# One transformer kernel: norms by running sums of squares, the first up units split early, and the recurrence's tiles in the order of their data

## The diff under test

- Three norms (post-mix, query input, before the second FFN): VectorE adds each squared tile to the one before, so that tiles 0 to 6 come to TensorE as one sum; two ones products take the place of eight.
- The first two up1 units are loaded a second time, into a buffer that the late modulation has left, and GpSimd splits them as soon as mixo1 has freed its halves.
- In rprep the key is worked on first, then the receptance, then the value; the key's sum stands inside the second unit and the bonus sum behind the third; the barrier between rlora and rprep is left out, and the first small products stand behind the first key unit.
- In the NSA stage four of the eight mean products come first, ahead of all units, in banks of their own.
- In the cross attention the keys' squares, sums, roots and products move from kv3 to the query units, ahead of the queries' own.

```diff
+        def split_first_up(pool):
+            for j in range(2):
+                pool.wait_ge(late_full[j], 16 * (ADA_LATE // 4 - EARLY + 1))
+                pool.wait_ge(unit_done, U0["mixo1"] + DT - 1 + j)
+                nc.gpsimd.tensor_tensor(WH[:, j, :], AW[:, j, :], ZERO[:, 0:1].to_broadcast([P, D]), ALU.add)\
+                    .then_inc(s_split, 1)
+                pool.wait_ge(s_split, 2 * (SPLIT0["up1"] + j) + 1)
+                nc.gpsimd.tensor_tensor(WL["up1"][j], AW[:, j, :], WH[:, j, :], ALU.subtract).then_inc(s_split, 1)
...
+        RUN0 = {POST_MIX: 0, "query_input": DT - 2, PRE_FFN2: 2 * (DT - 2)}
+        def dve_run(dve, norm, k, first, ready):
+            n = first + k
+            dve.wait_ge(*ready)
+            if k > 1:
+                dve.wait_ge(g_run, RUN0[norm] + k - 1)
+            nc.vector.tensor_tensor(SQ[:, n % 4, :], SQ[:, n % 4, :], SQ[:, (n - 1) % 4, :], ALU.add).then_inc(g_run, 1)
+        def pe_run_sum(pe, norm, first, bank, ready, done):
+            pe.wait_ge(g_run, RUN0[norm] + DT - 2)
+            nc.tensor.matmul(psum[bank][:, :], con("ones"), SQ[:, (first + DT - 2) % 4, :], start=True, stop=False)
+            pe.wait_ge(*ready)
+            nc.tensor.matmul(psum[bank][:, :], con("ones"), SQ[:, (first + DT - 1) % 4, :], start=False, stop=True)\
+                .then_inc(done, DT)
         def act_square(act, norm, k, src):
             n = SQUARES[norm] + k
-            if n >= 4:
+            if norm in RUN0:
+                if k >= 4:
+                    act.wait_ge(g_run, RUN0[norm] + k - 3)
+                elif n >= 4:
+                    act.wait_ge(g_sum, SQUARES[norm])
+            elif n >= 4:
                 act.wait_ge(g_sum, n - 3)
...
-                    pe_sum(pe, POST_MIX, j - 2, 7)
                 if j == 2:
                     pe.wait_ge(x_sq, 1)
                     for k in range(DT):
                         last = nc.tensor.matmul(psum[5][:, 0:N_MEM], con("ones"), MSQ[:, k, :], start=(k == 0),
                                                 stop=(k == DT - 1))
                     last.then_inc(x_sum, 1)
-            for k in (DT - 2, DT - 1):
-                pe_sum(pe, POST_MIX, k, 7)
+            pe_run_sum(pe, POST_MIX, SQUARES[POST_MIX], 7, (g_sq, SQUARES[POST_MIX] + DT), g_sum)
             pe.wait_ge(x_mn, DT)
...
             pe_kv(pe, 4)
-            pe_up(pe, "up1", 0, lambda k: pe_kv(pe, 5, k, k + 1))
+            def last_part(k):
+                pe_kv(pe, 5, k, k + 1)
+                if k == DT - 1:
+                    for u in (U0["up1"], U0["up1"] + 1):
+                        pe.wait_ge(w_full[u % W_SLOTS], 16 * (u // W_SLOTS + 1))
+            pe_up(pe, "up1", 0, last_part)
             pe.wait_ge(o_z, DT + 6)
...
+            act.wait_ge(s_late, ADA_LATE)
+            for j in range(2):
+                act.dma_start(AW[:, j, :], stream[AT_STREAM["up1"] + j]).then_inc(late_full[j], 16)
...
         UK = U0["rkv"]
+        KEY_SUM_AT = 4
         EH = float(np.exp(-0.5))
         def pe_rprep(pe):
-            pe.wait_ge(s_lora, 16)
-            def sums(j):
+            lora = BASE["rlora"]
+            def key_sum(j):
                 pe.wait_ge(e_sq, j + 1)
                 nc.tensor.matmul(psum[5][:, :], con("blk"), SQ[:, 0, :], start=True, stop=True).then_inc(e_ss, 1)
-                pe.wait_ge(e_rp, j + 1)
-                nc.tensor.matmul(psum[6][:, :], con("blk"), SQ[:, 1, :], start=True, stop=True).then_inc(e_bs, 1)
-            for j in range(DT):
+            def small(j):
                 if j:
                     pe.wait_ge(e_sig, 2 * j)
+                else:
+                    pe.wait_ge(s_lora, 16)
+                    pe.wait_ge(s_act, lora.act + 5)
                 nc.tensor.matmul(psum[3][:, :], LR[0:64, 0, j * P:(j + 1) * P], ZL[0:64, 0, :], start=True, stop=True)
                 nc.tensor.matmul(psum[4][:, :], LR[64:128, 0, j * P:(j + 1) * P], ZL[64:128, 0, :], start=True,
                                  stop=True).then_inc(e_log, 1)
+            for j in range(DT):
+                if j:
+                    small(j)
                 for q in range(3):
                     if j:
                         pe.wait_ge(e_shift, 3 * j - 2 + q)
-                    pe_unit(pe, "rkv", 0, 3 * j + q, 0, 0, h_tiles, psum[q][:, :], None).then_inc(unit_done, 1)
-                    if q == 0 and j:
-                        sums(j - 1)
-            sums(DT - 1)
+                    elif q == 0:
+                        pe.wait_ge(s_ev, lora.ev + 3)
+                    pe_unit(pe, "rkv", 0, 3 * j + q, 0, 0, h_tiles, psum[q][:, :], None,
+                            ready=(lambda k: key_sum(j) if k == KEY_SUM_AT else None) if q == 1 else None)\
+                        .then_inc(unit_done, 1)
+                    if j == q == 0:
+                        small(0)
+                pe.wait_ge(e_rp, j + 1)
+                nc.tensor.matmul(psum[6][:, :], con("blk"), SQ[:, 1, :], start=True, stop=True).then_inc(e_bs, 1)
         def act_rprep(act):
             sw, a, cs, ex, rt = TMP[0], TMP[1], TMP[2], TMP[3], TMP[4]
+            def kept(j, q, dst):
+                act.wait_ge(unit_done, UK + 3 * j + q + 1)
+                nc.scalar.activation(dst[:, j, :], psum[q][:, :], ACT.Copy, scale=OMU[:, 4 + 3 * j + q:5 + 3 * j + q])\
+                    .then_inc(e_keep, 1)
             for j in range(DT):
+                if j == 0:
+                    kept(j, 0, KT)
                 act.wait_ge(e_log, j + 1)
                 if j:
                     act.wait_ge(e_done, j)
                 nc.scalar.activation(sw, psum[3][:, :], ACT.Sigmoid, bias=prm("w0", j)).then_inc(e_sig, 1)
                 nc.scalar.activation(a, psum[4][:, :], ACT.Sigmoid, bias=prm("a0", j)).then_inc(e_sig, 1)
-                for q, dst in enumerate((KT, RT, RV)):
-                    act.wait_ge(unit_done, UK + 3 * j + q + 1)
-                    nc.scalar.activation(dst[:, j, :], psum[q][:, :], ACT.Copy, scale=OMU[:, 4 + 3 * j + q:5 + 3 * j + q])\
-                        .then_inc(e_keep, 1)
+                if j:
+                    kept(j, 0, KT)
                 act.wait_ge(e_kk, j + 1)
                 nc.scalar.activation(SQ[:, 0, :], TMP[5], ACT.Square).then_inc(e_sq, 1)
+                act.wait_ge(e_ss, j + 1)
+                nc.scalar.activation(TMP[7], psum[5][:, :], ACT.Sqrt).then_inc(e_root, 1)
                 act.wait_ge(e_scan, j + 1)
                 nc.scalar.activation(rt, cs, ACT.Exp, scale=-EH).then_inc(e_dec, 1)
                 nc.scalar.activation(ex, ex, ACT.Exp, scale=-EH).then_inc(e_dec, 1)
                 nc.scalar.activation(TMP[6], cs, ACT.Exp, scale=EH).then_inc(e_dec, 1)
-                act.wait_ge(e_ss, j + 1)
-                act.wait_ge(e_dec, 3 * j + 3)
-                nc.scalar.activation(cs, psum[5][:, :], ACT.Sqrt).then_inc(e_root, 1)
+                kept(j, 1, RT)
+                kept(j, 2, RV)
         def dve_rprep(dve, steps):
             V = nc.vector
-            sw, a, cs, ex, inc, kk, inv = TMP[0], TMP[1], TMP[2], TMP[3], TMP[4], TMP[5], TMP[6]
-            k2, nrm = sw, cs
+            sw, a, cs, ex, inc, kk, inv, nrm = TMP[0], TMP[1], TMP[2], TMP[3], TMP[4], TMP[5], TMP[6], TMP[7]
+            k2 = sw
+            def shifted(j, q, dst):
+                dve.wait_ge(e_keep, 3 * j + q + 1)
+                V.scalar_tensor_tensor(dst[:, 1:S], psum[q][:, 0:S - 1], prm("mu", 4 + 3 * j + q), dst[:, 1:S],
+                                       ALU.mult, ALU.add).then_inc(e_shift, 1)
+                dve.wait_ge(e_shift, 3 * j + q + 1)
             for j in range(DT):
                 k, r, v = KT[:, j, :], RT[:, j, :], RV[:, j, :]
-                for q, dst in enumerate((k, r, v)):
-                    dve.wait_ge(e_keep, 3 * j + q + 1)
-                    V.scalar_tensor_tensor(dst[:, 1:S], psum[q][:, 0:S - 1], prm("mu", 4 + 3 * j + q), dst[:, 1:S],
-                                           ALU.mult, ALU.add).then_inc(e_shift, 1)
-                dve.wait_ge(e_shift, 3 * j + 3)
+                shifted(j, 0, k)
                 V.tensor_scalar(kk, k, prm("kk", j), None, ALU.mult).then_inc(e_kk, 1)
                 dve.wait_ge(e_sig, 2 * j + 2)
...
                 dve.wait_ge(e_scan, j + 1)
                 steps.link(dve, V.tensor_scalar(k2, a, 1.0, prm("ka", j), ALU.subtract, ALU.mult))
                 steps.link(dve, V.scalar_tensor_tensor(k2, k2, 1.0, k, ALU.add, ALU.mult))
-                if j:
-                    dve.wait_ge(e_bs, j)
-                V.scalar_tensor_tensor(SQ[:, 1, :], r, prm("rk", j), k2, ALU.mult, ALU.mult).then_inc(e_rp, 1)
-                dve.wait_ge(e_dec, 3 * j + 3)
-                V.tensor_copy(DEC[:, j, :], inc[:, CHUNK - 1:S:CHUNK])
-                dve.wait_ge(e_rp, j + 1)
-                V.tensor_tensor(r, r, inc, ALU.mult)
-                V.tensor_tensor(k, k2, inv, ALU.mult)
                 dve.wait_ge(e_root, j + 1)
```

(122 more changed lines are left out.)

10 lines of the change are left out of this document (removed).

## The program it belongs to

```python
# first block, between its two halves
x = x + gt_m * rms_norm(y @ w_mix_o, g_post_mix)          # post-mix norm
h = rms_norm(x, g_pre_ffn) * (1 + sc_f) + sh_f
y = conv_ffn(h, w_up, ...)                                # up1: 44 units, down1
# second block: RWKV-7 recurrence, 16 heads of 64
r, k, v, zw, za, zg = split(token_shift(rms_norm_2(x) @ w_in_2, mu))
w = -softplus(-(w0 + tanh(zw) @ w2)) - 0.5
a = sigmoid(a0 + za @ a2)
kk = k * k_k
kk = kk / max(sqrt(sum(kk * kk)), 1e-12)                  # per head
k = k * (1 + (a - 1) * k_a)
y = rwkv7_scan(r, exp(-exp(w)), k, v, -kk, kk * a)
y = group_norm(y) + sum(r * k * r_k) * v                  # mean and variance per head
# ... NSA attention, merge, then
h = h + merged @ w_mix_out
q = rms_norm_2(rms_norm_2(h) @ wq, ca_q_gain)             # query_input, then per head of 256
k = rms_norm_2(mem_keys, ca_k_gain)                       # 256 memory positions
h = h + attention(q, k, v) @ wo                           # cao
h = h + conv_ffn_2(rms_norm_2(h, norm_ffn), ...)          # up2, down2
```

## Baseline

| | |
|---|---|
| median of the timed runs | 2469.97 us |
| the profiled execution | 2460.67 us, its span 2458.9 us |
| TensorE busy | 2315.2 us (94%) |
| VectorE / ScalarE / GpSimd busy | 44% / 28% / 50% |
| chain that ended last | PE 73%, POOL 10%, issue 7%, DVE 7% |
| granted clock over the run | 0.98 |

### One profiled run, no edit

One profiled execution on the slowest core, in us unless ns is written; L12 is line 12 of the kernel. 1 busy time (PEld: TensorE's weight loads), 2 busy tenths in 40 slices (PEclk: granted clock), 3 DMA queues, 4 the chain that ended last, 5 costly groups with the idle time before them and its releaser, 6 DMA issues.

```text
span 2458.9 us, 39719 instructions
## 1 busy us (share of the span) xinstructions
PE 2315.2 (94%) x15852; PEld 1681.9 (68%) x15852; DVE 1089.0 (44%) x1654; ACT 689.2 (28%) x1264; POOL 1227.0 (50%) x695
## 2 busy tenths in 40 slices
PE   4998999999999999989888999998999988999999
PEld 1445777688878744438885565666887776888777
DVE  5976762655530326663434334666223352322200
ACT  2125111333320214433333313773001231332200
POOL 1007886388877300000004434557777535788876
PEclk8999999999999999989998998999999999999999
DMA  7731542322323221210001231001224212233222
GB/s 275 250 103 35 197 154 86 98 94 95 101 86 98 91 84 61 68 63 4 4 4 35 86 124 65 2 2 52 95 95 134 86 43 69 86 94 101 94 87 101
DMA packets 61869, 215.47 MB, mean 88 GB/s; under 512 B 6817, under 2 KB 9002, under 8 KB 61730
## 3 DMA queue, kind: packets, MB, share of 16 engines
q1 hardware_dynamic: 48816, 175.61, 21.6%
q0 software_dynamic: 6448, 22.45, 2.6%
q10 hardware_dynamic: 6466, 15.38, 1.7%
HBM read 209.94 MB, written 9.76 MB: 89 GB/s over the span
## 4 chain that ended last, share of the span: by engine, by line
PE 73%; POOL 10%; issue 7%; DVE 7%; ACT 2%; DMA 1%; POOLq 0%; SPq 0%; ACTq 0%; DVEq 0%
PE banks L467 13%; PE banks L396 13%; PE banks L468 13%; PE banks L469 13%; POOL WH L432 5%; POOL WL_A L435 4%; PE banks L1684 3%; PE banks L1639 3%; PE banks L599 2%; PE banks L648 2%; PE banks L614 2%; PE banks L509 1%; DMA W<-stream 1%; PE banks L1980 1%; PE banks L1694 1%
## 5 line engine op out<-in xcount | busy, mean ns | idle before, releaser
L432 POOL TENSOR_TENSOR WH<-W,ZERO 128x1024 fp32r<-128x1024 f32 x220 | 427.1, 1941 | 359.9 <-PE banks L469 275.2
L435 POOL TENSOR_TENSOR WL_A<-W,WH 128x1024 fp32r<-128x1024 f32 x164 | 420.6, 2565 | 12.8
L396 PE MATMUL banks<-H,W 128*128 128x512 f32 x752 | 329.4, 597 | 17.0 <-ACT H L799 15.9
L467 PE MATMUL banks<-HF,WH 128*128 128x512 f32 x704 | 277.0, 394 | 11.2 <-DVE HF L561 7.6
L396 PEld LDWEIGHTS banks<-H,W 128*128 128x128 f32 x752 | 143.0, 191 | 201.7 <-issue 199.4
L468 PE MATMUL banks<-HF,WH 128*128 128x512 f32 x704 | 275.1, 391 | 0.0
L469 PE MATMUL banks<-HF,WL_A 128*128 128x512 f32 x704 | 275.1, 391 | 0.0
L457 POOL TENSOR_TENSOR WH<-W,ZERO 128x1024 fp32r<-128x1024 f32 x20 | 38.6, 1931 | 306.6 <-DVEq L380 203.9
L468 PE MATMUL banks<-HR,WH 128*128 128x512 f32 x416 | 166.7, 401 | 0.0
L467 PEld LDWEIGHTS banks<-HF,WH 128*128 128x128 f32 x704 | 132.8, 189 | 41.8 <-issue 7.9
L469 PEld LDWEIGHTS banks<-HF,WL_A 128*128 128x128 f32 x704 | 132.9, 189 | 28.0
(11 more groups left out here) (433 smaller groups left out, 4555.9 us busy)
## 6 DMA issues: line engine op xcount, KB each, us to landing
W<-stream SPq DMA_DIRECT2D x328, 512.0 KB, 3.5
BIG<-stream ACTq DMA_DIRECT2D x20, 512.0 KB, 6.2
BIG<-stream POOLq DMA_DIRECT2D x12, 512.0 KB, 6.8
bias_rows<-bias_lines POOLq DMA_DIRECT2D x1, 4096.0 KB, 21.5
BIG<-bias_rows POOLq DMA_DIRECT2D x1, 2816.0 KB, 14.2
X<-x_t POOLq DMA_DIRECT2D x1, 2048.0 KB, 16.6
bias_rows<-bias_lines POOLq DMA_DIRECT2D x1, 2048.0 KB, 19.8
BIG<-bias_rows POOLq DMA_DIRECT2D x1, 2048.0 KB, 10.9
```

What stands on the lines that cost most here:

```text
L396: last = nc.tensor.matmul(bank, W[:, slot, (lo + k) * P:(lo + k + 1) * P], r, start=(k == 0), stop=(k == len(rhs) - 1))
L432: nc.gpsimd.tensor_tensor(WH[:, half, :], W[:, slot, :], ZERO[:, 0:1].to_broadcast([P, D]), ALU.add)\
L435: nc.gpsimd.tensor_tensor(WL[stage][half], W[:, slot, :], WH[:, half, :], ALU.subtract)\
L467: nc.tensor.matmul(out_ap, w_hi, hi, start=start, stop=False)
```

## On the chip

Run time went down by 1.3%.

The changed kernel takes 2437.3 us (median of four runs, 2432.14 to 2440.73), beside 2471.71 us before (four runs, 2469.39 to 2476.83: the three known ahead of the forecast and one more): a ratio of 0.9866, 95% interval 0.9851 to 0.9881. That is 34 us less, where 39 were forecast, and 2437.3 lies inside the forecast range of 2422 to 2446. Behind this sum stand terms that missed on both sides.

The account below looks back on a forecast made before the run. The prediction took TensorE, busy 94% of the span, as the bound; 15 + 6.5 + 3 + 10.5 + 2.5 + 4 = 41.5 us, of which it kept 39, gave 2431 us, range 2422 to 2446 in 8 of 10 cases.

Parts of the forecast that it names:

- The recurrence: Recurrence's inputs reordered and barrier dropped: 3 us ahead of the first key unit plus 10.5 us behind the last value unit.
- the barrier ahead of it: Before the first key unit: the 1.87 us drain and the wait on the small products go, saving 3 us.
- its end: Behind the last value unit: only the value's copy, shift, bonus and drain stay, about 3.5 us; 10.5 us less.
- The feared wait in each of the eight tiles: Recurrence: the new order could make TensorE wait 6 us per tile, 48 in all, giving 2477 us; slower had chance 0.02.
- The keys' norm ahead of the queries': Cross attention: VectorE is free when kv3 ends, so the 4.9 us wait on the first exponentials mostly goes; 4 us.
- Eighteen ones products fewer: Three norms: two ones products replace eight, each 0.86 us on the chain; 15.5 us less 0.6 of tail, counted as 15.
- has room for the six additions per norm: Three norms: ScalarE and VectorE were said to have room for the six additions per norm.
- 0.6 us of tail: cao norm: an addition before its first product lengthens the tail and returns about 0.6 us of the saving.
- The forecast's reserve of 2.5 us for GpSimd: Total cut from 41.5 to 39 us because additions on VectorE slow GpSimd's splits a little.
- The first two up units split early: Behind mixo1: GpSimd splits them while mixo1 runs, no longer beside the norm's tiles; 6.5 us saved.
- Four mean products ahead of the NSA stage's units: NSA stage: four mean products move into TensorE's first wait on VectorE, 5.6 us long; 2.5 us saved.
- cao, part of the 15: cao norm: six ones products fewer, less 0.6 us for the longer tail; 4.6 us saved.

## Afterwards

### Why the prediction was right, and where it was wrong

The forecast was 2431 us, and 2437.3 were measured (0.9866 of before), inside its range. The direction and most of the size were right, because the parts that close gaps in TensorE's work pay. The main cause of the outcome is the new order of the recurrence's inputs: with it alone the kernel before fell from 2469.25 to 2455.36 us, 13.9 of the 34 us (interval 10 to 18.5). That the total came so near is partly luck: of the terms one was two to four times too large and one had the wrong sign, while another was too small and 11 us of the timed gain stand in no stage of the traces. The terms, one by one:

- **The recurrence, forecast at 13.5 us (3 for the barrier ahead of it, 10.5 for its end): right in the sum, not in its parts.** 13.9 us timed alone, 12.8 in the traces. The end gave more: the value's copy, shift and bonus are all that is left behind the last unit, and the chunks start 2.3 us after it instead of 15. That is 12.65 us less, or 11.8 once 0.86 is taken off for a sum that now stands in the tiles. The barrier gave 1.0 us instead of 3 in the changed kernel, and nothing in the kernel with this part alone. The drain behind it is gone, but the small products that waited for it only moved behind the first key unit, and the 64 products of 48 columns ahead of that unit took 8.9 and 10.3 us in these two kernels against 7.6 before, at a granted clock of 0.78 and 0.67 against 0.94; in the other five traces with the new order it is 9.1 to 10.1. Why the clock fell earlier there is open. The feared wait in each of the eight tiles didn't come: they follow each other at 23.57 us before and after.
- **The keys' norm ahead of the queries', forecast at 4 us: right in kind, too small.** The 4.9 us wait on the first exponentials went, and with this part put back the traces lose 7.4 us between mixo2 and the last scores. The forecast counted the wait alone; behind kv3 VectorE's whole chain of key reciprocals and products stood before the first scores could be reduced.
- **Eighteen ones products fewer, forecast at 15 us: wrong in size.** With them put back the kernel took 2442.76 us, 5.5 more by the medians and 7.4 by the ratios to before; in the traces it is 3.7 us: 2 lost behind mixo1, 3.9 gained in and behind mixo2, 1.9 in cao. The step that failed is that VectorE "has room for the six additions per norm": the additions were priced at nothing but 0.6 us of tail. An addition takes 0.69 us when GpSimd is quiet, but the median was 2.42 us, since GpSimd is splitting weights then. Two norms had TensorE wait for the last addition, 5.5 us behind mixo1 and 2.6 us behind cao. Behind mixo1 the six saved products (5.2 us) turned into a loss of 2 us. The forecast's reserve of 2.5 us for GpSimd looked at the other engine: in cao a low split that took 2.40 us before took 2.71 beside an addition.
- **The first two up units split early, forecast at 6.5 us: right by itself, and taken back ahead of the norm.** The norm's tiles are no longer slowed and TensorE is busy for all 23 us of the stretch from 447 to 470 us. But the same splits now run beside the additions, which took 13.71 us for six with them and 6.74 without. The forecast added the two terms as if they were apart. With the splits put back late the kernel took 2441.89 us (0.9884, interval 0.9851 to 0.9917), not to be told from the changed one, and its trace is level at the end of the first block. They can be had together: with the additions spread between the memory's tiles the kernel took 2425.81 us (0.9841, an interval that overlaps the changed kernel's), and the 5.5 us wait was gone. Five traces, one execution each, show both terms alone and together (us, from the reciprocal of the memory's norm, which VectorE takes beside mixo1, to the norm's first reciprocal, and from there to the reciprocal before the recurrence):

| kernel | to the norm | from there on |
|---|---|---|
| before | 25.9 | 423.8 |
| running sums, splits late | 21.5 | 424.6 |
| eight products, splits early | 25.9 | 416.8 |
| running sums, splits early (the changed kernel) | 28.9 | 416.8 |
| the same, additions between the memory's tiles | 21.7 | 415.2 |

Running sums alone give 4.4 us here, and 5.2 with the one saved product that stands ahead of the memory's reciprocal: what was forecast. Early splits alone give 7.0, where 6.5 were forecast. In this place each price was right, and what failed is that they were added.

- **Four mean products ahead of the NSA stage's units, forecast at a gain of 2.5 us: wrong sign.** Putting them back beside the units gave 2428.72 us, 8.6 us less by the medians and 6.7 by the ratios, with intervals that overlap; in the traces the stretch from the stage's first product to the fifth copied unit went from 52.8 to 48.6 us. The forecast saw four products fit into a wait at the start, and that wait did fall, from 5.6 to 3.0 us. It didn't look at the other four: they moved ahead as well, and the third of them needs VectorE's fourth centring, which stands in VectorE's order behind eight copies. VectorE sat idle for 6.3 us until ScalarE had brought out what they copy, and they took 6.1 us together. TensorE waited 3.9 us, and then ran at a granted clock of 0.58 for 6.7 us.
- **cao, part of the 15: forecast at 4.6 us** (six products, less 0.6 for the longer tail). The traces show 1.9. Behind its last unit the addition takes 1.88 us and TensorE waits 2.6 for it, where the forecast had 0.6.

By the traces the saved time is 23.3 us where the sum of the forecast's terms was 41.5; by the timed medians it is 34.4. The profiled execution of before was 11 us faster than its timed median, so the forecast's total comes out closer than its terms, and that is luck. Which stages those 11 us belong to is open; no trace of a median execution of before was taken. They go with the granted clock over the whole run: 0.980 in the profiled execution of before and 0.976 in one of 2469.97 us, against 0.980 to 0.982 in the four of the changed kernel.

The Trainium skill, "SBUF — State Buffer", section "SBUF: two separate sides", says that a VectorE instruction with two SBUF inputs and a GpSimd instruction reading SBUF hold a shared port pair exclusively, and the one that starts second is blocked to the end of the first. The trace agrees (changed kernel, GpSimd, then VectorE):

```profile
1866.59 2.73 POOL L435 TENSOR_TENSOR WL_C<-W,WH 128x1024 fp32r<-128x1024 f32 x1
```

```profile
1866.98 2.88 DVE L532 TENSOR_TENSOR SQ<-SQ 128x512 f32<-128x512 f32 x1
```

The addition of two SBUF tiles begins 0.39 us into the split and ends at 1869.86 us, 0.54 us after the split's end at 1869.32. An instruction of VectorE with one operand in PSUM (banks) that begins 0.96 us into a split isn't held up; it takes 0.75 us, the mean of all 66 such instructions (GpSimd, then VectorE):

```profile
486.82 1.89 POOL L432 TENSOR_TENSOR WH<-W,ZERO 128x1024 fp32r<-128x1024 f32 x1 [0.73 <-PE banks L479]
```

```profile
487.78 0.75 DVE L1263 SCALAR_TENSOR_TENSOR SQ<-banks,PRM,SQ 128x511 f32<-128x511 f32 x1 [3.29 <-ACT SQ L1243]
```

### What to carry to other kernels

- Price work that moves to VectorE at what it takes beside GpSimd, and look whether both operands lie in SBUF: here 0.69 us became 1.9 to 2.9. Work moved off a busy engine pays only where its last piece isn't late, so count the tail behind the last unit by itself. The same six products were worth 5.2 us where the additions ended in time, 3.9 and 1.9 in two other places, and -2 where the last addition came 5.5 us late.
- Two parts of a change that use the same two engines in the same stretch aren't to be added. Here running sums gave 5.2 us alone and early splits 7.0, and together about 5, until VectorE's order was changed.
- Before a product is moved ahead in TensorE's strict order, walk the other engine's order to what it waits for, with everything that stands in between and what that waits for in turn.

### What the runs showed that was not expected

- A wait costs more than its length. Behind the 5.5 us wait at mixo1's end the two ones products took 2.07 and 1.71 us, against 1.12 and 0.87 in the kernel without the wait; behind the 3.9 us wait in the NSA stage the granted clock was 0.58 for 6.7 us.
- The clock can fall without a wait. In the 64 products of 48 columns ahead of the recurrence TensorE was busy for 10.30 of 10.30 us in the kernel with the recurrence's part alone, and the granted clock went from 1.00 in the first 2.1 us to 0.50 in the last 6.2. Ahead of them it was 1.00, in products of 512 columns.
- Where VectorE's additions and the memory's tiles alternate, the additions took 0.68 us and pairs of the memory's tiles 4.64 us, beside the same splits that made the additions 2.2 to 2.8 us each when they stood in a row. Which instruction of VectorE pays for GpSimd depends, in these two traces, on where it stands against the splits. From the first of the eight tiles to the end of the last addition it took 17.0 us in this order, with four additions (410.62 to 427.67), and 22.5 us in the other, with six (410.59 to 433.05). How much of the gain comes from the two additions that start earlier and how much from the alternation was not parted.
- Executions of one kernel differed by 0.6% (before on one chip: 2459.85 us at a granted clock of 0.980 to 2475.53 at 0.974, over ten), as much as the smaller terms here. For those the distances between fixed points in the traces were the better measure.
